# Chunked delta rule: beta moved into the decay matrix, the state's decay applied to products, two scaled transposes of k and q instead of five

## The diff under test

Before, five scaled tiles were transposed where they were needed: k, k times beta, q, and, for the second chunk alone, q times the decay and k times beta times the decay. After it only k and q are scaled and transposed. The grams take k from the same tile on both sides. Beta is multiplied by GpSimd into the columns of the masked decay matrix, where v was multiplied by beta before. The state's product with k is multiplied by minus the decay, a factor for each token, in the subtraction on VectorE (four instructions of 128 columns in place of one of 512). The state's product with q goes to a PSUM bank of its own, is scaled by the decay on ScalarE (four instructions), and is added to the second chunk's output by VectorE; before it was accumulated in the output's bank. The tile `lq` of the second chunk is held until those products, `kT`, `qd` and three of the five scratch slots of the scaled tiles are gone.

```diff
@@ -778,7 +778,7 @@
             self.let(("gd", hf, t), "am", "gd", hf, t)
 
     def gdn_turn(self, hf, t, i):
-        tmp = self.s2(f"gt{t}{i // 2}")[:, i % 2, :]
+        tmp = self.s2(f"gt{t}")[:, i, :]
         b = self.hold("gt", hf, t, i)
         self.wait_ge(*self.at("dm", "gt", hf, t, i))
         for h in range(4):
@@ -787,13 +787,14 @@
         self.let(("gt", hf, t, i), "am", "gt", hf, t, i)
 
     def gdn_gram(self, hf, t):
-        kT, lq = self.s2(f"kT{hf}"), self.s(f"lq{hf}{t}")
+        lq = self.s(f"lq{hf}{t}")
         for hp in range(2):
             b = self.hold("gg", hf, t, hp)
-            self.wait_ge(*self.at("am", "gt", hf, t, 2))
+            for i in range(2):
+                self.wait_ge(*self.at("am", "gt", hf, t, i))
             for i in range(2):
                 h = 2 * hp + i
-                m = self.do.matmul(b[:, i * 256:(i + 1) * 256], kT[:, t, h * P:(h + 1) * P],
+                m = self.do.matmul(b[:, i * 256:(i + 1) * 256], lq[:, h * 256:h * 256 + P],
                                    lq[:, h * 256:(h + 1) * 256], start=True, stop=True)
             m.then_inc(*self.up("mx", ("gg", hf, t, hp)))
             self.let(("gg", hf, t, hp), "dm", "gg", hf, t, hp, 1)
@@ -876,7 +877,7 @@
         b = self.hold("gu", hf, t)
         self.wait_ge(*self.at("dm", "gz", hf))
         self.wait_ge(*self.at("am", "gN", hf, 6))
-        self.wait_ge(*(self.at("dm", "sd", hf) if t else self.at("pm", "rv", hf)))
+        self.wait_ge(*(self.at("dm", "sd", hf) if t else self.at("am", "cb", 2, hf, 1)))
         for h in range(4):
             hh = slice(h * P, (h + 1) * P)
             m = self.do.matmul(b[:, hh], N[:, t, hh], vs[:, t, hh], start=True, stop=True)
@@ -895,32 +896,27 @@
         self.let(("ss", hf), "am", "ss", hf)
 
     def gdn_delta(self, hf):
-        kd, S = self.s2(f"qd{hf}")[:, 1, :], self.s2(f"St{hf}")[:, 1, :]
-        b = self.hold("sd", hf)
-        self.wait_ge(*self.at("am", "ss", hf))
-        self.wait_ge(*self.at("am", "gt", hf, 1, 4))
-        for h in range(4):
-            hh = slice(h * P, (h + 1) * P)
-            m = self.do.matmul(b[:, hh], kd[:, hh], S[:, hh], start=True, stop=True)
-        m.then_inc(*self.up("mx", ("sd", hf)))
-        self.let(("sd", hf), "dm", "sd", hf)
+        lq, S = self.s(f"lq{hf}1"), self.s2(f"St{hf}")[:, 1, :]
+        for w, mark in (("sd", "dm"), ("sx", "am")):
+            b = self.hold(w, hf)
+            self.wait_ge(*self.at("am", "ss", hf))
+            for h in range(4):
+                hh, c = slice(h * P, (h + 1) * P), h * 256 + (P if w == "sx" else 0)
+                m = self.do.matmul(b[:, hh], lq[:, c:c + P], S[:, hh], start=True, stop=True)
+            m.then_inc(*self.up("mx", (w, hf)))
+            self.let((w, hf), mark, w, hf)
 
     def gdn_read(self, hf, t):
-        u, qd, S = self.s2(f"us{hf}")[:, t, :], self.s2(f"qd{hf}")[:, 0, :], self.s2(f"St{hf}")[:, 1, :]
+        u = self.s2(f"us{hf}")[:, t, :]
         la = self.s(f"la{hf}{t}")
         b = self.hold("so", hf, t)
         self.wait_ge(*self.at("am", "gu", hf, t))
         self.wait_ge(*self.at("dm", "gg", hf, t, 1, 1))
-        if t:
-            self.wait_ge(*self.at("am", "ss", hf))
-            self.wait_ge(*self.at("am", "gt", hf, 1, 3))
         for h in range(4):
             hh = slice(h * P, (h + 1) * P)
-            if t:
-                self.do.matmul(b[:, hh], qd[:, hh], S[:, hh], start=True, stop=False)
-            m = self.do.matmul(b[:, hh], la[:, h * 256 + P:h * 256 + 2 * P], u[:, hh], start=(t == 0), stop=True)
+            m = self.do.matmul(b[:, hh], la[:, h * 256 + P:h * 256 + 2 * P], u[:, hh], start=True, stop=True)
         m.then_inc(*self.up("mx", ("so", hf, t)))
-        self.let(("so", hf, t), "am", "so", hf, t)
+        self.let(("so", hf, t), "dm" if t else "am", "so", hf, t)
 
     def gla_turn(self, w):
         s = self.s2(f"l{w}")
@@ -1362,11 +1358,9 @@
 
     def gdn_turn(self, hf, t, i):
         lq = self.s(f"lq{hf}{t}").rearrange("p (h l n) -> p h l n", h=4, l=2)
-        name = (f"kT{hf}", f"lq{hf}{t}", f"lq{hf}{t}", f"qd{hf}", f"qd{hf}")[i]
-        o = lq[:, :, i - 1, :] if i in (1, 2) else h4(self.s2(name)[:, i - 3 if i else t, :])
         self.wait_ge(*self.at("mx", "gt", hf, t, i))
-        self.fresh(name)
-        self.do.copy(o, self.psg(4, "gt", hf, t, i)).then_inc(*self.up("am", ("gt", hf, t, i)))
+        self.fresh(f"lq{hf}{t}")
+        self.do.copy(lq[:, :, i, :], self.psg(4, "gt", hf, t, i)).then_inc(*self.up("am", ("gt", hf, t, i)))
 
     def gdn_level_m(self, hf):
         self.wait_ge(*self.at("mx", "gI", hf, 0))
@@ -1403,7 +1397,19 @@
         self.fresh(f"St{hf}")
         self.do.copy(self.s2(f"St{hf}")[:, 1, :], self.ps("ss", hf)).then_inc(*self.up("am", ("ss", hf)))
 
+    def gdn_delta(self, hf):
+
+        self.wait_ge(*self.at("mx", "sx", hf))
+        self.fresh(f"ho{hf}")
+        for h in range(4):
+            c = 8 + 4 * hf + h
+            a = self.do.mul(self.s2(f"ho{hf}")[:, 1, h * P:(h + 1) * P], self.ps("sx", hf)[:, h * P:(h + 1) * P],
+                            self.small("ex", 32)[:, c:c + 1])
+        a.then_inc(*self.up("am", ("sx", hf)))
+
     def gdn_read(self, hf, t):
+        if t:
+            return
         self.wait_ge(*self.at("mx", "so", hf, t))
         self.fresh(f"ho{hf}")
         self.do.copy(self.s2(f"ho{hf}")[:, t, :], self.ps("so", hf, t)).then_inc(*self.up("am", ("so", hf, t)))
@@ -1876,28 +1882,25 @@
         ex = self.small("ex", 32)
         egc, ekd = th(ex[:, 0:16])[:, :, hs], th(ex[:, 16:32])[:, :, hs]
         be = th(self.small("beta", 16))[:, :, hs]
-        c = {n: th(self.small(f"{n}{hf}", 8)) for n in ("cq", "cqd", "ck", "ckb", "crk", "ckd", "cv")}
+        c = {n: th(self.small(f"{n}{hf}", 8)) for n in ("cq", "ck", "ckb", "ckd")}
         self.wait_ge(*self.at("rs", ("cq", 0, hf)))
-        self.do.tensor_scalar(c["cq"], rq, 0.5 * P ** -0.5, None, ALU.mult).then_inc(*self.up("dm", ("c0", hf)))
-        self.wait_ge(*self.at("dm", "c0", hf))
-        self.wait_ge(*self.at("am", "gs"))
-        self.do.tensor_tensor(c["cqd"], c["cq"], egc, ALU.mult).then_inc(*self.up("dm", ("c1", hf)))
+        self.do.tensor_scalar(c["cq"], rq, 0.25 * P ** -0.5, None, ALU.mult).then_inc(*self.up("dm", ("c0", hf)))
         self.wait_ge(*self.at("rs", ("cq", 1, hf)))
         self.do.tensor_scalar(c["ck"], rk, 0.5, None, ALU.mult).then_inc(*self.up("dm", ("c2", hf)))
         self.wait_ge(*self.at("dm", "c2", hf))
         self.wait_ge(*self.at("dm", "be"))
         self.do.tensor_tensor(c["ckb"], c["ck"], be, ALU.mult).then_inc(*self.up("dm", ("c3", hf)))
-        self.do.tensor_tensor(c["ckd"], c["ck"], ekd, ALU.mult).then_inc(*self.up("dm", ("c4", hf)))
         self.wait_ge(*self.at("dm", "c3", hf))
-        self.do.tensor_tensor(c["crk"], c["ckb"], egc, ALU.mult).then_inc(*self.up("dm", ("c5", hf)))
-        self.do.tensor_scalar(c["cv"], be, 0.5, None, ALU.mult).then_inc(*self.up("dm", ("cf", hf)))
+        self.wait_ge(*self.at("am", "gs"))
+        self.do.tensor_tensor(c["ckd"], c["ckb"], ekd, ALU.mult).then_inc(*self.up("dm", ("c4", hf)))
+        self.do.tensor_scalar(self.small(f"ne{hf}", 4), egc[:, 1, :], -1.0, None, ALU.mult).then_inc(*self.up("dm", ("cf", hf)))
 
     def gdn_scale(self, hf, t, i):
-        c, z = (("ck", 1), ("ckb", 1), ("cq", 0), ("cqd", 0), ("crk", 1))[i]
+        c, z = (("ck", 1), ("cq", 0))[i]
         self.wait_ge(*self.at("dm", "cf", hf))
         self.wait_ge(*self.at("am", "cb", 1, hf, 1))
-        self.fresh(f"gt{t}{i // 2}")
-        self.do.tensor_tensor(h4(self.s2(f"gt{t}{i // 2}")[:, i % 2, :]), h4(self.s2(f"b{z}{hf}")[:, t, :]),
+        self.fresh(f"gt{t}")
+        self.do.tensor_tensor(h4(self.s2(f"gt{t}")[:, i, :]), h4(self.s2(f"b{z}{hf}")[:, t, :]),
                               bc(th(self.small(f"{c}{hf}", 8))[:, t, :], P), ALU.mult).then_inc(*self.up("dm", ("gt", hf, t, i)))
 
     def gdn_gram(self, hf, t):
@@ -1953,10 +1956,22 @@
                                   bc(th(self.small(f"ckd{hf}", 8))[:, 0, :], P), ALU.mult).then_inc(*self.up("dm", ("gu", hf)))
 
     def gdn_delta(self, hf):
-        v = self.s2(f"b2{hf}")[:, 1, :]
         self.wait_ge(*self.at("mx", "sd", hf))
-        self.wait_ge(*self.at("pm", "rv", hf))
-        self.do.scalar_tensor_tensor(v, self.ps("sd", hf), -1.0, v, ALU.mult, ALU.add).then_inc(*self.up("dm", ("sd", hf)))
+        self.wait_ge(*self.at("am", "cb", 2, hf, 1))
+        self.wait_ge(*self.at("dm", "cf", hf))
+        for h in range(4):
+            v = self.s2(f"b2{hf}")[:, 1, h * P:(h + 1) * P]
+            d = self.do.scalar_tensor_tensor(v, self.ps("sd", hf)[:, h * P:(h + 1) * P], self.small(f"ne{hf}", 4)[:, h:h + 1], v,
+                                             ALU.mult, ALU.add)
+        d.then_inc(*self.up("dm", ("sd", hf)))
+
+    def gdn_read(self, hf, t):
+        if not t:
+            return
+        v = self.s2(f"ho{hf}")[:, 1, :]
```

(41 more changed lines are left out.)

## What the kernel has to compute

```python
def gated_delta_rule_chunked(q, k, v, g, beta):
    gc = jnp.cumsum(g, axis=-1)
    decay = jnp.exp(jnp.where(incl, gc[..., :, None] - gc[..., None, :], -jnp.inf))
    kk = jnp.einsum('bhnid,bhnjd->bhnij', k, k)
    lower = jnp.where(strict, beta[..., :, None] * kk * decay, 0.0)
    rhs = jnp.concatenate([beta[..., None] * v, (beta * jnp.exp(gc))[..., None] * k], axis=-1)
    sol = lax.linalg.triangular_solve(lower, rhs, left_side=True, lower=True, unit_diagonal=True)
    u, w = sol[..., :dv], sol[..., dv:]
    a_qk = jnp.einsum('bhnid,bhnjd->bhnij', q, k) * decay
    q_dec = q * jnp.exp(gc)[..., None]
    k_dec = k * jnp.exp(gc[..., -1:] - gc)[..., None]
    g_end = jnp.exp(gc[..., -1])
    # for each chunk, with the state carried over:
    delta = u_c - jnp.einsum('bhcd,bhde->bhce', w_c, state)
    o = jnp.einsum('bhcd,bhde->bhce', q_c, state) + jnp.einsum('bhij,bhje->bhie', a_c, delta)
    state = ge[..., None, None] * state + jnp.einsum('bhcd,bhce->bhde', k_c, delta)
```

## Where the time went without the edit

| what | value |
|---|---|
| timed runs, median of 3 (lowest to highest) | 1259.02 us (1258.76 to 1259.37) |
| span of the profiled execution | 1258.1 us |
| VectorE busy | 804.2 us (64%) |
| ScalarE busy | 686.1 us (55%) |
| GpSimd busy | 124.8 us (10%) |
| HBM traffic over the span | 174 GB/s |

### Its profile

One profiled execution on the slowest core, in us unless ns is written; L12 is line 12 of the kernel. 1 busy time (PEld: TensorE's weight loads), 2 busy tenths in 40 slices (PEclk: granted clock), 3 DMA queues, 4 the chain that ended last, 5 costly groups with the idle time before them and its releaser, 6 DMA issues.

```text
span 1258.1 us, 17995 instructions
## 1 busy us (share of the span) xinstructions
PE 1248.0 (99%) x7362; PEld 1049.9 (83%) x7362; DVE 804.2 (64%) x1087; ACT 686.1 (55%) x1017; POOL 124.8 (10%) x113
## 2 busy tenths in 40 slices
PE   9999999999999999999999999999999999999997
PEld 7888888888888888888888887888888888899896
DVE  5657755566788566566566988836775755654543
ACT  6665644443777645444447766546755363644543
POOL 1130000000221210000000312010320000201001
PEclk9999999999999999999999999999999999999999
DMA  8755466865454657665536444333456543565661
GB/s 291 223 165 182 148 222 201 265 189 167 152 162 152 218 159 247 201 189 182 185 126 204 153 135 146 108 103 101 136 199 234 184 142 127 181 204 184 185 197 53
DMA packets 119219, 220.22 MB, mean 175 GB/s; under 512 B 8304, under 2 KB 54128, under 8 KB 119136
## 3 DMA queue, kind: packets, MB, share of 16 engines
q1 hardware_dynamic: 115024, 205.81, 51.3%
q0 software_dynamic: 2672, 10.20, 2.5%
q10 hardware_dynamic: 1440, 3.05, 0.6%
HBM read 215.88 MB, written 3.15 MB: 174 GB/s over the span
## 4 chain that ended last, share of the span: by engine, by line
PE 97%; DMA 1%; ACT 1%; DVE 1%; issue 0%; ACTq 0%; DVEq 0%
PE ps L400 26%; PE ps L402 25%; PE ps L401 25%; PE ps L492 2%; PE ps L493 2%; PE ps L491 2%; PE ps L808 1%; PE ps L417 1%; PE ps L666 1%; PE ps L796 1%; PE ps L1063 1%; PE ps L785 1%; PE ps L1048 1%; DMA ar<-in_mem 0%; PE ps L768 0%; PE ps L596 0%
## 5 line engine op out<-in xcount | busy, mean ns | idle before, releaser
L1581 DVE TENSOR_TENSOR spl<-raw,spl 128x1024 fp32r<-128x1024 f32 x387 | 475.4, 1249 | 164.4 <-ACT spl L1096 163.1
L1096 ACT CAST spl<-raw 128x1024 fp32r<-128x1024 f32 x387 | 400.0, 1050 | 204.8 <-PE ps L402 97.0
L400 PE MATMUL ps<-spl,xs 128*128 128x512 f32 x928 | 371.3, 400 | 0.0
L402 PE MATMUL ps<-spl,xs 128*128 128x512 f32 x928 | 362.2, 390 | 0.0
L401 PE MATMUL ps<-spl,xs 128*128 128x512 f32 x928 | 361.4, 389 | 0.0
L402 PEld LDWEIGHTS ps<-spl,xs 128*128 128x128 f32 x928 | 174.1, 188 | 37.4
L400 PEld LDWEIGHTS ps<-spl,xs 128*128 128x128 f32 x928 | 174.4, 188 | 35.7 <-issue 1.5
L401 PEld LDWEIGHTS ps<-spl,xs 128*128 128x128 f32 x928 | 174.5, 188 | 34.2 <-issue 0.5
L400 PE MATMUL ps<-spl,ys 128*128 128x512 f32 x496 | 198.3, 400 | 0.1
L402 PE MATMUL ps<-spl,ys 128*128 128x512 f32 x496 | 193.6, 390 | 0.0
L401 PE MATMUL ps<-spl,ys 128*128 128x512 f32 x496 | 193.2, 390 | 0.0
(11 more groups left out here) (327 smaller groups left out, 1221.3 us busy)
## 6 DMA issues: line engine op xcount, KB each, us to landing
raw<-in_w_in SPq DMA_DIRECT2D x112, 512.0 KB, 3.7
raw<-in_w_gate_up SPq DMA_DIRECT2D x176, 256.0 KB, 4.2
raw<-in_mlp_w SPq DMA_DIRECT2D x64, 512.0 KB, 4.4
raw<-in_w_down SPq DMA_DIRECT2D x44, 512.0 KB, 4.4
raw<-in_w_out SPq DMA_DIRECT2D x24, 512.0 KB, 4.2
raw<-in_xattn_wk SPq DMA_DIRECT2D x8, 512.0 KB, 4.2
raw<-in_xattn_wv SPq DMA_DIRECT2D x8, 512.0 KB, 4.7
raw<-in_w_branch_gdn SPq DMA_DIRECT2D x8, 512.0 KB, 3.5
```

The lines of the kernel that those rows point to most:

```text
L400: self.do.matmul(bank, xh, hi, start=start, stop=False)
L402: m = self.do.matmul(bank, xl, hi, start=False, stop=stop)
L1096: self.do.copy(self.k.spl[:, u % NH, 0, :], self.k.raw[:, u % NR, :]).then_inc(*self.up("hi", (u,)))
L1581: self.do.tensor_tensor(lo, self.k.raw[:, u % NR, :], hi.bitcast(F32), ALU.subtract).then_inc(*self.up("lo", (u,)))
```

## Timing with the edit

The edit hardly moved the run time (-0.28%).

The changed kernel took 1255.46 us (median of 7 runs, 1255.03 to 1257.67) beside 1259.02 us (median of 7 runs) for the kernel before: ratio 0.9972, 95% interval 0.9963 to 0.9981. That is 3.6 us faster.

What follows compares the result with a forecast made beforehand. The prediction took TensorE to bound the kernel: 32 fewer transposes at 0.109 us save 3.5 us, all else zero, so 1259.0 - 3.5 = 1255.5 us, 8 times in 10 between 1254.2 and 1257.0.

Steps and rivals of the forecast that it cites:

- What bounds the stage: Whole kernel and changed delta-rule stage: TensorE bounds, busy 1248.0 of 1258.1 us and all 30.00 us of a delta-rule stretch.
- The price: Turn step of the delta rule: 0.109 us per transpose, from groups of 1.31 and 2.18 us in the chain of waits.
- What is taken off VectorE and ScalarE counts as zero: Delta-rule stage: eight scalings on VectorE and eight copies of about 0.60 us on ScalarE removed, entering the sum as zero.
- GpSimd's multiplication by beta is hidden: Decay matrix, before the first grams: four added 128x512 multiplications, 3.1 us per half, hidden by over 10 us of margin.
- The strongest way to the other side: Delta step: ScalarE waits for the state's product with q, TensorE lacks split units 3 us per half; 1262 us; slower 0.04.
- the ring of split units: Six split units feeding TensorE, claimed to cover the delay from small ScalarE and VectorE instructions in the delta step.
- a reordered slot: Part of the slower case: a slot changed in order adds as much as the 3 us wait for split units.

## Review

### Why the prediction was right, and where a step of it was off

**The main cause.** The kernel became 3.6 us faster (medians 1259.02 and 1255.46 us, ratio 0.9972, interval 0.9963 to 0.9981) because TensorE, which is busy for 99% of the span, transposes 32 tiles of 128x128 fewer, at 0.109 us each: 32 x 0.109 = 3.5 us. With 32 unread transposes put back on TensorE alone, the kernel took 1259.30 us, where the kernel before took 1259.47 us on the same chip (ratio 0.9997, interval 0.9989 to 1.0006). With 64 it took 1263.03 us. The stretch of the chain of waits around the delta rule, read between two marks that all these kernels have, was 353.47, 356.98 and 360.48 us with none, 32 and 64 of them, 0.1095 us for each, and 356.97 us in the kernel before.

**What bounds the stage.** The prediction said that TensorE does, from 30.00 of 30.00 us busy in a stretch of the delta rule and from a chain of waits that names nothing else there. That held. The price had to be read from the chain, not from the durations: a transpose is shown with 272 ns, but twelve of them in a row take 1.31 us, since each starts before the one ahead of it has ended.

**What is taken off VectorE and ScalarE counts as zero.** That held, and was shown by itself: with eight scalings (9.2 us of VectorE) and eight copies (4.7 us of ScalarE) put back and the transposes left out, the kernel took 1256.35 us, ratio 0.9973 (0.9962 to 0.9984) to the kernel before on the same chip, where the changed kernel has 0.9972.

**GpSimd's multiplication by beta is hidden.** Right in its effect; its size and its margin were off. The prediction put it at 3.1 us more for each half, left out that GpSimd's multiplication of v by beta (4.4 us in all) goes, and gave it over 10 us until the first grams. The timeline of the changed kernel, GpSimd in the first half, then VectorE's first use of each chunk's decay matrix:

```profile
715.10 5.19 POOL L2186 TENSOR_TENSOR ar<-ar,con 128x512 f32<-128x512 f32 x1 [4.76 <-DVE ar L1903]
720.37 1.04 POOL L2189 TENSOR_TENSOR ar<-ar,sml 128x512 f32<-128x512 f32 x1
721.37 1.74 POOL L2186 TENSOR_TENSOR ar<-ar,con 128x512 f32<-128x512 f32 x1
...
723.19 1.05 POOL L2189 TENSOR_TENSOR ar<-ar,sml 128x512 f32<-128x512 f32 x1
...
728.69 1.62 DVE L1915 TENSOR_TENSOR ar<-ps,ar 128x256 f32<-128x256 f32 x4 [1.67 <-PE ps L797]
...
734.03 1.62 DVE L1915 TENSOR_TENSOR ar<-ps,ar 128x256 f32<-128x256 f32 x4 [2.19 <-PE ps L797]
```

The decay matrices were ready at 720.37 + 1.04 = 721.41 and 723.19 + 1.05 = 724.24 us, the second 9.1 us after GpSimd began, where two masks took 3.02 us in the kernel before. TensorE's grams don't read them; VectorE does, when it multiplies the grams by them out of PSUM, from 728.69 and 734.03 us on. So 7.3 us of margin were left for the first chunk and 9.8 us for the second, and VectorE stood waiting for the grams and not for GpSimd. In the kernel before both matrices were ready at 718.33 us and first read at 730.64 us, 12.3 us later. The new multiplications themselves were cheap (1.04 and 1.05 us); it was the mask, unchanged in the source, that took 5.19 us while VectorE worked beside it.

**The strongest way to the other side** was that ScalarE, working in order, waits in the delta step for the state's product with q and lets the ring of split units run dry. ScalarE did wait, 3.7 us in all, and its eight new multiplications took 2.3 us; TensorE's chain has no wait there. (The 1262 us that the prediction gave for this case is about 1255.5 us and two waits of 3 us; were a reordered slot to add as much again in each half, as it said, the sum would be 1267.5 us.) The risk that the runs did show is another one: with the work put back on VectorE and ScalarE three times over, the kernel took 1266.53 us, and there TensorE waited for scaled tiles that it was to transpose (2.77 us at 724.8 us and 1.12 us at 787.6) and for VectorE's late read of a product (2.81 us), not for a split unit. A ring of buffers covers delays of what goes through the ring. It does nothing for a tile that is made only one step ahead of its use in TensorE's own order.

### What to carry to other kernels

When one engine is busy for the whole of a stage, price a change by what it takes out of that engine's own stream, at the start-to-start spacing in the chain of waits rather than at the duration of one instruction, and count what it takes from the others as zero, as long as the bound engine doesn't wait for them. Before work is added to another engine, look for the tightest place at which the bound engine waits for it directly, and count the time from the tile's making to its use. Two marks in the chain that both kernels have, around the changed stage, measure a change of 0.3% better than the spans, which carry the luck of unrelated loads: here equal work gave 356.97 and 356.98 us between them, while single timed runs of the kernel before lay between 1258.45 and 1260.56 us on one chip.

### What the runs showed of the hardware

GpSimd and VectorE slow each other when both work on tensors in SBUF, and which of them pays differs from place to place. In the changed kernel GpSimd's mask of 128x512, with 1.5 us on average in the kernel before, took 5.19 us from 715.10 us on. VectorE in that time:

```profile
714.97 1.22 DVE L1587 TENSOR_TENSOR spl<-raw,spl 128x1024 fp32r<-128x1024 f32 x1
716.11 1.29 DVE L1903 TENSOR_TENSOR ar<-ar,sml 128x512 f32<-128x512 f32 x2
717.31 1.22 DVE L1587 TENSOR_TENSOR spl<-raw,spl 128x1024 fp32r<-128x1024 f32 x1
718.45 0.68 DVE L1877 SCALAR_TENSOR_TENSOR ar<-ar 128x512 f32<-128x512 f32 x1
720.41 1.55 DVE L1877 SCALAR_TENSOR_TENSOR ar<-ar 128x512 f32<-128x512 f32 x1 [1.28 <-ACT ar L1343]
```

The mask started 0.13 us after the first of these instructions and ended 1.2 us after VectorE's row of five had ended at 719.13 us; VectorE's five took their usual times. It goes the other way as well: the last row, the same instruction as the one above it, started 0.04 us after GpSimd's multiplication at 720.37 us and took 1.55 instead of 0.68 us. In the kernel before, VectorE paid and GpSimd's two masks took 3.02 us from 715.31 us on: VectorE's row there shows three scalings in 3.00 us, where two took 1.28 us elsewhere, and a split of 2.30 instead of 1.22 us.

```profile
714.18 3.00 DVE L1900 TENSOR_TENSOR ar<-ar,sml 128x512 f32<-128x512 f32 x3
717.11 2.30 DVE L1581 TENSOR_TENSOR spl<-raw,spl 128x1024 fp32r<-128x1024 f32 x1
```

In the kernel with three times the off-engine work, VectorE's added scalings from 715 to 718 us, with GpSimd busy, and from 722 to 728 us, with GpSimd idle (shortest, median and longest in ns):

```profile
L1917 DVE TENSOR_TENSOR ar<-ar,sml x3: 684/1416/1670, 715.1 to 717.6; 128x512 f32<-128x512 f32 x3
```

```profile
L1917 DVE TENSOR_TENSOR ar<-ar,sml x7: 680/692/696, 722.6 to 727.3; 128x512 f32<-128x512 f32 x7
```

The Trainium skill, in "SBUF — State Buffer", section "Who interferes with whom", states that a VectorE instruction with two inputs in SBUF contends with a GpSimd instruction that reads SBUF, and that the order of issue decides which of the two is blocked. The trace agrees: GpSimd was held up where it started 0.13 us behind VectorE, and VectorE where it started 0.04 us behind GpSimd. Here GpSimd was held through a row of five VectorE instructions.

After 2.77 us of idle time TensorE's products of 512 columns came 0.43 us apart, with a granted clock of 0.50 from 728 to 730 us (the lower of its two levels, 1.2 GHz), and then 0.23 us apart again. The Trainium skill, in "TensorE: Matmul & The Clock Gate", section "Wait — 56ns, not 53.3ns?", states 426.7 ns for 512 columns at the lower level, with which the trace agrees, and 215.7 ns at the higher one; the trace has 0.23 us there, and the measurement decides.
